# A two-layer streaming encoder: two reloads of x moved behind a later point of head 7, turned rows copied out ahead of the next squares, and the lambda work moved by two tiles

**Profiler page.** One profiled execution on the slowest core, in us unless ns is written; L12 is line 12 of the kernel. 1 busy time (PEld: TensorE's weight loads), 2 busy tenths in 40 slices (PEclk: granted clock), 3 DMA queues, 4 the chain that ended last, 5 costly groups with the idle time before them and its releaser, 6 DMA issues.

```text
span 2031.0 us, 43134 instructions; the slowest of 8 cores (2012.3 to 2031.0 us)
## 1 busy us (share of the span) xinstructions
PE 1860.4 (92%) x14888; PEld 953.0 (47%) x14888; DVE 828.6 (41%) x1912; ACT 774.5 (38%) x1085; POOL 678.2 (33%) x1257
## 2 busy tenths in 40 slices
PE   4799998998597999999999998989789999999997
PEld 2455554555353444444444455445334444444443
DVE  4666775667365121111114435555464111211134
ACT  5456654565353211111133325666543111111232
POOL 5645554454122423332253011011024223233332
PEclk9899999999798999999999999999799999999999
DMA  9756665665726224315055464454543402122012
GB/s 235 131 95 115 117 112 113 120 114 91 147 48 126 59 42 67 58 21 104 1 90 83 83 113 78 78 101 88 146 97 64 83 1 52 32 42 42 1 73 104
DMA packets 215154, 171.00 MB, mean 84 GB/s; under 512 B 155584, under 2 KB 197728, under 8 KB 210272
## 3 DMA queue, kind: packets, MB, share of 16 engines
q0 software_dynamic: 12192, 82.19, 22.4%
q1 hardware_dynamic: 200304, 77.15, 18.4%
q10 hardware_dynamic: 2448, 8.91, 1.4%
HBM read 176.42 MB, written 38.30 MB: 106 GB/s over the span
## 4 chain that ended last, share of the span: by engine, by line
PE 73%; DMA 8%; issue 5%; SPq 5%; DVE 4%; POOL 3%; ACT 1%; DVEq 0%; ACTq 0%; POOLq 0%
PE ps L1398 23%; PE pf L1380 12%; PE po L1380 11%; DMA akv<-kv 4%; PE po L1314 4%; PE pf L1240 4%; PE pf L1447 3%; PE pf L1454 2%; PE pf L1443 2%; SPq L505 2%; PE ps L1277 2%; PE pf L1248 2%; PE ps L1491 2%; PE po L1525 2%; PE pf L1422 1%
## 5 line engine op out<-in xcount | busy, mean ns | idle before, releaser
L995 DVE TENSOR_TENSOR h<-ps,h 128x1024 f32<-128x1024 f32 x136 | 166.6, 1225 | 731.0 <-PE ps L1398 731.0
L1143 ACT ACTIVATE pt<-ps 128x1024 bf16<-128x1024 f32 (+2 forms) x312 | 299.6, 964 | 229.8 <-PE ps L1277 169.3
L1162 ACT ACTIVATE rl<-po 128x512 f32<-128x512 f32 (+1 forms) x160 | 84.8, 532 | 490.4 <-PE po L1380 484.3
L1240 PE MATMUL pf<-wqkv,A 128*128 128x384 bf16 x1088 | 231.9, 333 | 11.7 <-DVE kv L893 7.2
L744 POOL TENSOR_TENSOR h1a<-rl 128x512 bf16<-128x512 f32 (+1 forms) x160 | 147.8, 926 | 255.0 <-ACT rl L1162 253.3
L744 POOL TENSOR_TENSOR h1b<-rl 128x512 bf16<-128x512 f32 (+1 forms) x160 | 145.1, 911 | 254.8 <-ACT rl L1162 254.0
L1314 PE MATMUL po<-vx,pt 128*128 128x129 bf16 x2176 | 178.1, 225 | 34.3 <-DVE oc L903 33.7
L1209 ACT ACTIVATE pt<-ps 128x768 bf16<-128x768 f32 (+2 forms) x184 | 154.1, 866 | 99.1 <-DVE ps L1028 51.1
L1314 PEld LDWEIGHTS po<-vx,pt 128*128 128x128 bf16 x2176 | 128.4, 99 | 87.3 <-issue 82.2
L1162 ACT ACTIVATE rl<-pf 128x512 f32<-128x512 f32 (+1 forms) x160 | 85.3, 533 | 153.5 <-PE pf L1380 140.1
L1099 ACT ACTIVATE jk<-h 128x1024 bf16<-128x1024 f32 x68 | 71.8, 1056 | 159.5 <-DVE h L995 92.9
(11 more groups left out here) (141 smaller groups left out, 2516.6 us busy)
## 6 DMA issues: line engine op xcount, KB each, us to landing
akv<-kv SPq DMA_DIRECT2D x136, 128.0 KB, 3.2
y<-ys SPq DMA_DIRECT2D x17, 512.0 KB, 2.6
cv<-cavx POOLq DMA_DIRECT2D x8, 1040.0 KB, 16.2
ck<-cakt POOLq DMA_DIRECT2D x8, 1024.0 KB, 10.9
w1b<-w_ff POOLq DMA_DIRECT2D x4, 2048.0 KB, 13.4
w2b<-w_ff POOLq DMA_DIRECT2D x4, 2048.0 KB, 14.2
h<-x ACTq DMA_DIRECT2D x13, 512.0 KB, 15.0
wqkv<-w_a_qkv POOLq DMA_DIRECT2D x16, 384.0 KB, 8.0
```

The lines of the kernel that those rows point to most:

```text
L995: e.tensor_tensor(h[:, t, :], PS[k % 2][:].rearrange("p a n -> p (a n)"), h[:, t, :], ALU.add).then_inc(*hadd_done[l].up())
L1143: e.activation(out=PT[g % 3][:, :, 0:n], in_=PS[g % 2][:, :, 0:n], func=AF.Exp, scale=0.125).then_inc(*exp_done.up())
L1162: e.activation(out=RL[fc % 2][:, 0:n], in_=ring4(k)[:, 0:n], func=AF.Relu).then_inc(*relu_done[l].up())
L1240: ins = e.matmul(PF[:, q % 2, 0:384], A[:, kc, t * 128:(t + 1) * 128], W[u % 2][:, kc, :], start=(kc == 0), stop=(kc == 7))
```

**Old kernel.**

| | us |
|---|---|
| time, median of 3 runs | 2034.87 (2029.3 to 2036.95) |
| the profiled execution: time | 2033.53 |
| the profiled execution: span of the slowest core | 2031.0 |
| spans of the 8 cores | 2012.3 to 2031.0 |
| PE busy | 1860.4 (92%) |
| DVE, ACT, POOL busy | 828.6, 774.5, 678.2 |
| layer 0 attention, with the lead-in, on the slowest core | to about 656 |

**Reference program.**

```python
for l in range(DEPTH):                      # DEPTH = 2
    if l < N_A:                             # layer 0: differential attention
        hn = rmsnorm(h, g_attn[l])
        q, k, v = jnp.split(hn @ w_a_qkv[l], 3, axis=-1)
        q, k = rope(q...), rope(k...)       # 8 heads x 2 x 64
        lam = diff_lambda(a_lambda[l], lam0)
        o = (softmax(q1 k1) - lam * softmax(q2 k2)) @ v
        o = rmsnorm(o, a_subln[l]) * (1.0 - lam0)
        h = h + o @ w_a_o[l]
    else:                                   # layer 1: band attention on a shared K/V
        k_sh, v_sh = jnp.split(rmsnorm(h, g_kv) @ w_kv, 2, axis=-1)
        h = h + band_attn(rmsnorm(h, g_attn[l]) @ w_b_q, k_sh, v_sh, b_rel) @ w_b_o
    h = h + jnp.square(jax.nn.relu(rmsnorm(h, g_mlp[l]) @ w_ff1[l])) @ w_ff2[l]
y = rmsnorm(h, g_final)                     # also returned: the new k, v of both layers
```

**Patch.** The reloads of x into h's tiles 16 and 13 are issued together on SyncE, behind the first step after head 7's streamed cache block (they stood at item 135, and behind the last block). With them moves the wait for all stores and transposes of the 11 buffers. ON's fourth buffer leaves tile 13's place, for which TMJ becomes bfloat16. In the lead-in ACT copies a tile's turned rows out before it takes the squares of three tiles later. DVE's lambda sums, ACT's exponential, lambda's value and the store of e8 come later.

```diff
--- before.py
+++ after.py
@@ -354,8 +354,8 @@
         QK16 = [at("qk16_%d" % i, 54272 + 512 * i if i < 5 else B_AT + 26368 + 1536 * (i - 5), [128, 2, 128], BF16) for i in range(11)]
         OC = at("oc", 57344, [128, 2, 258], F32)
         OF = [at("of%d" % i, 57344 + 2112 + 1056 * i, [128, 2, 129], F32) for i in range(2)]
-        TMJ = at("tmj", 57344 + 4224, [128, 2, 129], F32)
-        ON = [at("on%d" % i, (62624, 63136, 63648, 56832, 64768)[i], [128, 2, 128], BF16) for i in range(5)]
+        TMJ = at("tmj", 57344 + 4224, [128, 2, 129], BF16)
+        ON = [at("on%d" % i, (62624, 63136, 63648, 62112, 64768)[i], [128, 2, 128], BF16) for i in range(5)]
         gsubr = at("gsubr", 57344 + 6816, [128, 128], F32)
         S8 = [at("s8_%d" % i, 57344 + 7328 + 32 * i, [128, 8], F32) for i in range(3)]
 
@@ -528,25 +528,25 @@
                     if q < 136:
                         turn_queries_keys(q)
                         store_keys_values(q)
-                    if q == 14:
+                    if q == 16:
                         e.wait_ge(ext_done.sem, ext_done.at(2))
                         e.dma_start(out=e8_d, in_=e8[:]).then_inc(*e8_out.up())
-                    if q == 135:
-
-                        for i in range(11):
-                            e.wait_ge(kv_out[i].sem, kv_out[i].at(ALL_USES[i]))
-                            e.wait_ge(qk_in[i].sem, qk_in[i].at(ALL_USES[i]))
-                        e.wait_ge(v_done.sem, v_done.at(136))
-                        e.dma_start(out=h[:, 16, :], in_=x_d[SEQ:NTOK, :]).then_inc(*x_in[16].up())
                 for n in L0["done"][g - 2]:
                     turn_block(n)
                 if g == L0["cache_done"][7] + 1:
                     e.wait_ge(pv_done.sem, pv_done.at(L0["cache_done"][7] + 1))
                     e.dma_start(out=grow[:], in_=g_mlp_d[0].partition_broadcast(128)).then_inc(*grow_in.up())
+
+                    for i in range(11):
+                        e.wait_ge(kv_out[i].sem, kv_out[i].at(ALL_USES[i]))
+                        e.wait_ge(qk_in[i].sem, qk_in[i].at(ALL_USES[i]))
+                    e.wait_ge(v_done.sem, v_done.at(136))
+                    for t in (16, 13):
+                        e.dma_start(out=h[:, t, :], in_=x_d[t * 128:(t + 1) * 128, :]).then_inc(*x_in[t].up())
                 if g == L0["count"] + 2:
                     for i in range(5):
                         e.wait_ge(o_in[i].sem, o_in[i].at((71 - i) // 5 + 1))
-                    for t in (13, 14, 15):
+                    for t in (14, 15):
                         e.dma_start(out=h[:, t, :], in_=x_d[t * 128:(t + 1) * 128, :]).then_inc(*x_in[t].up())
                 for k in L0["norms"][g - 2]:
                     turn_rows(k)
@@ -976,9 +976,9 @@
                         products(q)
                     else:
                         add_rows(0, q, q - 136)
-                    if q == 12:
+                    if q == 14:
                         lambda_sums()
-                    if q == 15:
+                    if q == 16:
                         lambda_value()
                 for n in L0["done"][g - 1]:
                     block_squares(n)
@@ -1122,10 +1122,10 @@
                     load_x(9 + 2 * t)
                 if 10 + 2 * t < NT:
                     load_x(10 + 2 * t)
+                first_rows_out(t)
                 if t + 3 < NT:
                     first_squares(t + 3)
-                first_rows_out(t)
-                if t == 13:
+                if t == NT - 1:
                     e.wait_ge(lam_step.sem, lam_step.at(2))
                     e.activation(out=lams[:, 2:4], in_=lams[:, 0:2], func=AF.Exp).then_inc(*lam_exp.up())
 
```

**After the run.** New time over old: 0.9926, so faster.

| | before | after |
|---|---|---|
| time, median of 7 runs each, us | 2034.09 | 2021.81 |
| ratio after / before, 95% interval | | 0.9926 (0.9903 to 0.995) |
| spans of the 8 cores, us | 2012.3 to 2031.0 | 2002.3 to 2016.6 |

The kernel is 0.74% faster by the ratio, which is 15.1 us with 10.2 to 19.7 us as its bounds, and 12.3 us faster by the medians of the table. In two of the seven executions of the kernel after, one half of the chip ran at a lower clock; the ratio leaves such executions out, and without them the median is 2020.3 us, 13.8 us under the kernel before.

What follows compares the result with a forecast made beforehand. PE, busy for 92% of the span, was taken as the bound, so only its idle places could pay: 2.5 + 4.5 + 4.6 = 11.6 us, 11 taken, 2034.87 - 11 = 2024 us, between 2012 and 2033.

Steps and rivals of the forecast that it cites:

- The start: Lead-in: tile 0's copy runs before tile 3's squares, PE starts about 3.3 us earlier, some 2.5 us left.
- the rest of the lead-in would keep the lead: After the first projection: a steady loop through POOL follows, so some 2.5 us of the earlier start are left.
- The wait in SyncE's queue: End of head 7's projections: transpose issued some 20 us earlier lands with the weight loads, 4.5 us gained, not 17.
- Tile 13's rows: End of attention: with tile 13 loaded early PE goes on at 641.8 instead of 646.4 us, 4.6 us gained.
- the time at the lower clock: Next 9.58 us after the second idle time: matmuls at 0.43 instead of 0.22 us; shorter idling may save part.
- The sum: Whole kernel: gains of 2.5 + 4.5 + 4.6 = 11.6 us, of which 11 are taken.
- The discount of 0.6 us for contention among loads: Whole kernel: 11 us taken of the 11.6 us sum, as contention among loads gives back a little.
- The slower side: Head 7: earlier transposes and the extra 512 KB reload stretch weight loads, PE waits for W1 and W2, some 2042 us.

Runs made afterwards that it cites:

- the first part alone: Kernel before with only the wait for the stores and tile 16's reload moved behind head 7's cache block: ratio 0.997, 6.1 us less.
- the second alone: Kernel before with tile 13 reloaded together with tile 16 at item 135, ON and TMJ buffers changed, wait unmoved: ratio 0.9977, 4.7 us less.

**Why the prediction was right in its sum, and where a term was off.**

The time was predicted at 2024 us, 11 us less than before; the median of the kernel after was 2021.81 us against 2034.09 us of before, and the ratio of 0.9926 (0.9903 to 0.995) stands for 15 us with 10 to 20 us as its bounds. The main cause of the measured outcome is the idle time of PE that the change takes out at the end of layer 0's attention, in two places. Where the output projections begin, a wait of 17.24 us became 13.51 us, since the turned blocks no longer stand in SyncE's queue behind the wait for the last stores. Where they end, a wait of 9.98 us became 5.17 us, since tile 13's rows of x are there already. With the first part alone the kernel took 0.30% less, with the second alone 0.23% less, with the lead-in alone 0.12% less (an interval that reaches to no change); together 0.65%, and the whole change has 0.74%.

- The start. The prediction had the first projection begin 3.3 us earlier, once ACT copies tile 0's turned rows before it waits for the x of tile 3, and 2.5 us of that remain. The copy did run earlier, at 16.98 us, but PE started at 20.29 instead of 22.08 us, 1.75 us earlier in the median of the cores: it then waited for the first weights, which land at 20.05 us. This step missed its size, because the prediction looked only at what ended the wait last and not at what would come next. That the rest of the lead-in would keep the lead was right: the stage from there to the first values took 55.05 us, 55.25 before. Whether the lead lasts to the end is not shown: with the new lead-in alone, the first output projection came at 548.1 us, 547.9 before.
- The wait in SyncE's queue. The prediction took 4.5 us, not the 17 us of the whole idle time, because the transpose would be issued 20 us earlier into the same weight loads that had held the store for 21.94 us, and would land when they do. This mechanism held: the transpose took 19.79 us and landed at 544.7 us, just behind W1's load at 543.5 us. The stage between the last projection and the first output projection became 3.8 us shorter on the median core, and 4.5 us with this part alone. The reason was tested: with the load of W1's first 2 MB moved out of the way the transpose took 7.97 us, and PE waited 0.44 us instead of 13.51.
- Tile 13's rows. The prediction took 4.6 us, the distance from the transpose's landing to the old restart of PE, and left open whether a shorter idle time also shortens the time at the lower clock. The stage from the last values to the MLP became 5.75 us shorter, and 5.5 us with this part alone. PE's idle time in it fell from 9.8 to 4.8 us in the median of the cores, 5.0 us where 4.6 were forecast. What the clock adds is not clear: on the slowest cores the 32 matmuls behind the idle time took 9.58 us before and 5.21 + 3.61 = 8.82 us after, but 9.86 us with tile 13's early reload alone. In the median of the cores they took 9.4 us before and 8.9 us in both other kernels, but also 9.1 and 9.6 us in two kernels in which this idle time had not changed.
- The sum. 2.5 + 4.5 + 4.6 = 11.6 us were forecast, and 1.75 + 3.8 + 5.75 = 11.3 us are found in these three places. That the sums agree so well is in part luck: the first two terms were 0.75 and 0.7 us too large, the third 1.15 us too small, and each is known only to 1 or 2 us. The measured 12 to 15 us are 1 to 4 us more; that rest has no place in the prediction, and no run explains it. The discount of 0.6 us for contention among loads has nothing that shows it: the load of two tiles of x behind the cache block, at 572 us, fell into a slice (555 to 605 us) in which the DMA engines were busy for 3 tenths of the time.
- The slower side, in which earlier transposes and the second reload stretch the weight loads until PE waits for W1 and W2, did not come: W1's first load took 23.5 us to land instead of 22.7, and PE did not wait for it. The reload does seem to cost something in the old place: with tile 13 reloaded early but ahead of the transposes, the way to the first output projection was 0.9 to 2.8 us longer. The change avoids that by moving both.

The Trainium skill, on the page "DMA: Bandwidth & Descriptors" in the section "Issuing engines are not separate DMA queues", says that DMAs started by ScalarE, SyncE or GpSimd run on the same 16 DMA engines and interleave. The traces agree: transposes issued by SyncE took 19.79 us beside two weight loads issued by GpSimd, 7.97 us beside one.

**What to carry to other kernels.**

A wait placed in an in-order DMA queue holds every transfer behind it, also those of other buffers; put it as late as its consumer permits. But freeing the queue is not freeing the engines: the gain is bounded by what the freed transfer meets next, so look for large prefetches issued in the same stretch, and move those that are needed latest (here 2 MB that were wanted over 100 us later held PE for some 13 us, and moving them was worth 8 us of the kernel's time). Before crediting an earlier start, find the second-latest of the things awaited: here the weights landed 2 us after the copy, once that was moved forward, had ended.

**What the runs showed of the hardware.**

A DMA transpose of 64 KB, SBUF to SBUF, took 2.2 us where the DMA engines were nearly idle (583 us in the kernel before, DMA share 0.05), 2.49 us beside the reload of one tile of x and 3.69 us beside two, 7.97 us beside one weight load of 1280 KB, 19.2 to 19.8 us with another of 2 MB beside it, and 13.8 to 14.4 us beside a load of 2 MB. Granted clock around the second idle time, first the kernel before (core 7), then the kernel after (core 3): the columns are the stretch, its length, busy time of PE, PEld, DVE, ACT and POOL, granted clock, DMA share, GB/s.

```profile
636.50:646.50 10.00, 0.07 (x1) 0.10 (x2) 1.02 (x2) 0.00 (x0) 0.00 (x0) 0.74 0.75 195
646.50:652.00 5.50, 5.50 (x15) 1.97 (x16) 2.16 (x3) 1.15 (x2) 0.73 (x2) 0.54 1.08 227
652.00:656.00 4.00, 4.00 (x20) 1.82 (x19) 2.49 (x3) 1.15 (x2) 0.73 (x2) 1.00 0.05 11
```

```profile
629.00:634.30 5.30, 0.21 (x1) 0.00 (x0) 1.88 (x2) 1.15 (x2) 0.73 (x2) 0.99 0.66 125
634.30:640.00 5.70, 5.25 (x17) 1.91 (x18) 0.97 (x2) 0.00 (x0) 0.00 (x0) 0.71 0.84 201
640.00:643.50 3.50, 3.50 (x17) 1.61 (x18) 2.18 (x3) 1.15 (x2) 1.50 (x2) 1.00 1.01 200
```

After 10 us of idling, PE worked 5.5 us near the lower level of 1.2 GHz (0.54 of full speed) before it was back at 2.4 GHz. After the change the clock was granted nearly in full over the 5.2 us of idling (0.99), and was lower in the work right behind it (0.71 over 5.7 us). So on this core halving the idle time did not avoid the lower clock. On two cores of the kernel after it did not fall at all. Timeline of PE on one of them, core 2:

```profile
624.86 3.61 PE L1248 MATMUL pf<-wo,B 128*128 128x512 bf16 x16 [3.08 <-DMA B<-on]
631.14 3.61 PE L1248 MATMUL pf<-wo,B 128*128 128x512 bf16 x16 [2.66 <-DVE h L943]
```

There PE idled 3.08 and 2.66 us with 16 matmuls between, the granted clock was 1.00 from 620 to 640 us, and 16 matmuls took 3.61 us each time, where 32 took 8.4 to 9.7 us on the cores of the kernel before.
